# Side tiles moved to another pair of PSUM banks, and 16 instead of 10 idle matmuls in the opening

**Profile.** One profiled execution on the slowest core, in us unless ns is written; L12 is line 12 of the kernel. 1 busy time (PEld: TensorE's weight loads), 2 busy tenths in 40 slices (PEclk: granted clock), 3 DMA queues, 4 the chain that ended last, 5 costly groups with the idle time before them and its releaser, 6 DMA issues.

```text
span 1150.6 us, 15616 instructions; the slowest of 8 cores (1148.4 to 1150.6 us)
## 1 busy us (share of the span) xinstructions
PE 1121.4 (97%) x5582; PEld 546.4 (47%) x5690; DVE 528.0 (46%) x760; ACT 267.2 (23%) x442; POOL 156.5 (14%) x264
## 2 busy tenths in 40 slices
PE   8999999999999999999999999999999999999997
PEld 3455455444444444444455545554444444444444
DVE  2854555322248433412566545542222763442356
ACT  2223422111124333100022343212111343330000
POOL 4411200000013010200120120000000221000000
PEclk9999999999999999999999999999999999999999
DMA  9894775455566574764366439464443717444412
GB/s 153 142 172 122 151 140 94 59 81 83 92 94 112 89 115 82 116 107 73 74 130 145 102 82 187 80 102 60 76 66 57 128 38 116 86 74 79 81 61 91
DMA packets 49083, 114.85 MB, mean 100 GB/s; under 512 B 20720, under 2 KB 22256, under 8 KB 48496
## 3 DMA queue, kind: packets, MB, share of 16 engines
q0 software_dynamic: 25488, 88.09, 47.6%
q1 hardware_dynamic: 23520, 25.75, 8.0%
HBM read 189.33 MB, written 8.39 MB: 172 GB/s over the span
## 4 chain that ended last, share of the span: by engine, by line
PE 96%; issue 1%; ACT 1%; DVE 1%; DMA 1%; DVEq 0%; ACTq 0%; POOLq 0%
PE ps L299 63%; PE ps L576 19%; PE ps L465 5%; PE ps L550 5%; PE ps L313 3%; PE ps L405 1%; DMA regR<-xT 1%; PE ps L486 0%; ACT regQ L709 0%; ACT t L722 0%; PE ps L472 0%; DVE t L771 0%; DVE regQ L835 0%; PE ps L318 0%; DVE regP L779 0%
## 5 line engine op out<-in xcount | busy, mean ns | idle before, releaser
L299 PE MATMUL ps<-regR,ring 128*128 128x512 bf16 (+1 forms) x3016 | 604.7, 356 | 8.6 <-ACT t L722 5.4
L299 PEld LDWEIGHTS ps<-regR,ring 128*128 128x128 bf16 x3072 | 297.9, 98 | 299.0 <-issue 7.7
L576 PE MATMUL ps<-ring,regP 128*128 128x512 bf16 (+1 forms) x1035 | 220.3, 372 | 1.1
L1017 POOL DMA_DIRECT2D ring<-wblk x144 | 77.4, 542 | 713.6 <-PE ps L299 577.9
L576 PEld LDWEIGHTS ps<-ring,regP 128*128 128x128 bf16 x1056 | 103.3, 98 | 118.0
L299 PE MATMUL ps<-regP,ring 128*128 128x512 bf16 x628 | 143.1, 379 | 0.6
L941 DVE TENSOR_TENSOR regP<-t 128x512 bf16<-128x512 f32 x128 | 87.8, 692 | 118.2 <-ACT t L753 118.2
L901 DVE TENSOR_TENSOR t<-ps,t 128x512 f32<-128x512 f32 x64 | 44.1, 692 | 180.5 <-ACT t L735 180.5
L753 ACT ACTIVATE t<-ps 128x512 f32<-128x512 f32 x128 | 76.2, 597 | 138.4 <-PE ps L299 133.6
L299 PEld LDWEIGHTS ps<-regP,ring 128*128 128x128 bf16 x640 | 62.6, 98 | 75.5
L735 ACT ACTIVATE t<-ps,colv 128x512 f32<-128x512 f32 x64 | 43.8, 687 | 189.9 <-PE ps L299 189.9
(11 more groups left out here) (77 smaller groups left out, 587.2 us busy)
## 6 DMA issues: line engine op xcount, KB each, us to landing
ring<-wblk POOLq DMA_DIRECT2D x128, 512.0 KB, 7.4
bigW<-wbig POOLq DMA_DIRECT2D x4, 2048.0 KB, 21.7
regQ<-x SPq DMA_DIRECT2D x16, 512.0 KB, 4.6
y<-regQ SPq DMA_DIRECT2D x15, 512.0 KB, 2.6
ring<-wblk POOLq DMA_DIRECT2D x16, 384.0 KB, 8.3
regR<-xT POOLq DMA_DIRECT2D x16, 256.0 KB, 12.7
ring<-wfirst POOLq DMA_DIRECT2D x10, 128.0 KB, 12.0
t<-ln1g SPq DMA_DIRECT2D x2, 512.0 KB, 21.6
```

The lines of the kernel that those rows point to most:

```text
L299: i = e.matmul(ps[:, bank, o:o + n], lhsT=l, rhs=r, start=k == 0, stop=k == len(pairs) - 1)
L576: i = e.matmul(ps[:, bank, 0:n], lhsT=hid[:, fc, tt * 128:(tt + 1) * 128], rhs=W[:, k, c0:c0 + n], start=fc == 0, stop=fc == 31)
L1017: e.dma_start(out=ring[:, i % NS, 0:nk * ncol], in_=wb_d[b * 128:(b + 1) * 128, 0:nk * ncol]).then_inc(l_slot[i % NS], 16)
```

**Old kernel.**

- time, median of 3 runs: 1152.03 us (1151.85 to 1152.81)
- the profiled execution's own time: 1153.07 us
- its span (slowest core, core 4): 1150.6 us; all cores 1148.4 to 1150.6 us
- TensorE (PE) busy: 1121.4 us, 97% of the span
- VectorE (DVE) / ScalarE (ACT) / GpSimd (POOL) busy: 528.0 / 267.2 / 156.5 us
- chain of waits that ended last: PE 96%, issue 1%, ACT 1%, DVE 1%, DMA 1%
- granted TensorE clock, by core: 0.996 to 0.999

**Reference program.**

```python
p = x @ w_in                 # [B_A | C_A | H_A | U_B | V_B | GATE_A | GATE_B]
a = b_a * conv3(c_a * h_a, conv_w)                  # width 1536
v = layernorm(gelu(v_b))                            # width 1024
mixed = einsum('hij,bcjhd->bcihd', w_s, v) + b_s    # per head, chunks of 128 tokens
bb = gelu(u_b) * mixed
mix = (sigmoid(g_a) * (a @ w_pa) + sigmoid(g_b) * (bb @ w_pb)) @ w_o
x1 = layernorm(ALPHA * x + mix)
out = layernorm(ALPHA * x1 + relu(x1 @ w_ff1)**2 @ w_ff2)
```

**Modification.**

`side_bank` gives each side tile a bank pair. In slot 2 this is the pair of the thirds that the next third will use, and else 4/5, as before. The waits are rewritten to fit: a tile in slot 2 waits for the evictions of the second third instead of those of the side tile ahead of it; the first third of the next step, or the first Y group, waits for the eviction of the slot-2 tile. The gelu of `su` waits for one product of VectorE fewer. The opening has 16 idle matmuls in place of 10.

```diff
+V_AT = {tt: at for at, tt in V_SLOTS.items()}
+def side_bank(st, at):
+    ca, slot = at
+    return 2 * ((third_no(st, ca, 2) + 1) % 2) if slot == 2 else 4
...
-                    for _ in range(N_WARM):
+                    for _ in range(16):
                         e.matmul(ps[:, 7, :], lhsT=regP[:, 0:128], rhs=regP[:, 0:512], start=True, stop=True)
...                                     # PE, "third"
+                                elif i == 0 and ca - 1 in (5, 6, 7):
+                                    e.wait_ge(a_gv, st * 8 + V_SLOTS[ca - 1, 2] + 1)
+                                elif i == 0 and ca - 1 >= 8:
+                                    e.wait_ge((d_m, a_gu)[p], st * 16 + 4 * (ca - 1 - 8) + 3)
...                                     # PE, "v"
-                            if tt == 0:
+                            bank = side_bank(st, V_AT[tt])
+                            if V_AT[tt][1] == 2:
+                                e.wait_ge(a_c, third_no(st, V_AT[tt][0], 2))
+                                e.wait_ge(d_ch, third_no(st, V_AT[tt][0], 2))
+                            elif tt == 0:
...
-                                    i = e.matmul(ps[:, 4 + c, :], ...)
+                                    i = e.matmul(ps[:, bank + c, :], ...)
...                                     # PE, "su"
+                            at = (8 + h // 2, h % 2 * 2 + half)
+                            bank = side_bank(st, at)
...
+                            elif at[1] == 2:
+                                e.wait_ge(a_c, third_no(st, at[0], 2))
+                                e.wait_ge(d_ch, third_no(st, at[0], 2))
                             else:
-                                e.wait_ge(d_m, n)
+                                e.wait_ge(d_m, n - (at[1] == 3))
...
-                            if (h, half) != (0, 0):
-                                e.wait_ge(a_gu, n)
-                            group(5, ...)
+                            if (h, half) != (0, 0) and at[1] != 2:
+                                e.wait_ge(a_gu, n - (at[1] == 3))
+                            group(bank + 1, ...)
...                                     # PE, stage Y, oc == 0, "ya"
-                                e.wait_ge(*((a_c, third_no(st, 11, 2)), (d_ch, third_no(st, 11, 2)))[half])
+                                e.wait_ge((d_m, a_gu)[half], st * 16 + 15)
...                                     # ACT, "su"
-                            if st and n == 16:
+                            if n % 16 >= 2:
+                                e.wait_ge(d_bb, n - 1)
+                            elif st:
                                 e.wait_ge(d_hid, 64)
-                            elif n % 16:
-                                e.wait_ge(d_bb, n)
```

More of the change, by code:

```diff
@@ L464, in stage_a @@
                                 for c in range(2):
-                                    i = e.matmul(ps[:, 4 + c, :], lhsT=xT[:, kc, ts], rhs=bigW[:, kc, c * 512:(c + 1) * 512], start=kc == 0, stop=kc == 7)
+                                    i = e.matmul(ps[:, bank + c, :], lhsT=xT[:, kc, ts], rhs=bigW[:, kc, c * 512:(c + 1) * 512], start=kc == 0, stop=kc == 7)
                             i.then_inc(pe_v, 1)
@@ L485, in stage_a @@
                             for c in range(4):
-                                i = e.matmul(ps[:, 4, c * 128:(c + 1) * 128], lhsT=vn_sb[:, half * 4 + c, h * 128:(h + 1) * 128], rhs=wsTb[:, h, :], start=True, stop=True)
+                                i = e.matmul(ps[:, bank, c * 128:(c + 1) * 128], lhsT=vn_sb[:, half * 4 + c, h * 128:(h + 1) * 128], rhs=wsTb[:, h, :], start=True, stop=True)
                             i.then_inc(pe_s, 1)
@@ L489, in stage_a @@
                                 slot_ready(st, W_PLAN["U"][h // 2])
-                            if (h, half) != (0, 0):
-                                e.wait_ge(a_gu, n)
-                            group(5, [(U[:, kc, (h % 2) * 128:(h % 2 + 1) * 128], xT[:, kc, half * 512:(half + 1) * 512]) for kc in range(8)], pe_u)
+                            if (h, half) != (0, 0) and at[1] != 2:
+                                e.wait_ge(a_gu, n - (at[1] == 3))
+                            group(bank + 1, [(U[:, kc, (h % 2) * 128:(h % 2 + 1) * 128], xT[:, kc, half * 512:(half + 1) * 512]) for kc in range(8)], pe_u)
                 def stage_y(st):
@@ L708, in stage_a @@
                                 e.wait_ge(d_cc, 8)
-                            e.activation(out=rq[tt].rearrange("p (a b) -> p a b", a=2), in_=ps[:, 4:6, :], func=AF.Gelu_apprx_tanh).then_inc(a_gv, 1)
+                            e.activation(out=rq[tt].rearrange("p (a b) -> p a b", a=2), in_=ps[:, side_bank(st, V_AT[tt]):side_bank(st, V_AT[tt]) + 2, :], func=AF.Gelu_apprx_tanh).then_inc(a_gv, 1)
                             if tt:
@@ L717, in stage_a @@
                             e.wait_ge(pe_u, n + 1)
-                            if st and n == 16:
+                            if n % 16 >= 2:
+                                e.wait_ge(d_bb, n - 1)
+                            elif st:
                                 e.wait_ge(d_hid, 64)
-                            elif n % 16:
-                                e.wait_ge(d_bb, n)
-                            e.activation(out=t2[2 * (n % 2)][:], in_=ps[:, 5, :], func=AF.Gelu_apprx_tanh).then_inc(a_gu, 1)
+                            e.activation(out=t2[2 * (n % 2)][:], in_=ps[:, side_bank(st, (8 + h // 2, h % 2 * 2 + half)) + 1, :], func=AF.Gelu_apprx_tanh).then_inc(a_gu, 1)
                 def stage_y(st):
@@ L882, in stage_a @@
                             gu, m = t2[2 * (n % 2)], t2[2 * (n % 2) + 1]
+                            bank = side_bank(st, (8 + h // 2, h % 2 * 2 + half))
                             e.wait_ge(pe_s, n + 1)
@@ L885, in stage_a @@
                                 e.wait_ge(d_cc, 8)
-                            e.scalar_tensor_tensor(out=m[:].rearrange("p (c i) -> p c i", c=4), in0=ps[:, 4, :].rearrange("p (c i) -> p c i", c=4),
+                            e.scalar_tensor_tensor(out=m[:].rearrange("p (c i) -> p c i", c=4), in0=ps[:, bank, :].rearrange("p (c i) -> p c i", c=4),
                                                    scalar=colv[:, CV_VG + h:CV_VG + h + 1], in1=Cc[:, h:h + 1, :].broadcast_to([128, 4, 128]),
```

**Estimate beforehand.** The prediction took TensorE to bound the kernel where the change acts: 10.6 us from the bank pairs plus 1.8 us from the opening, 12.4 us off 1152.0 us, gave 1139.6 us, range 1137.5 to 1142.5 us.

**Outcome.** Change in run time: -1.2%.

The changed kernel took 1138.22 us (median of 4 runs, 1137.87 to 1138.59), the kernel before 1152.03 us on the same chip: a ratio of 0.9878, 95% interval 0.9859 to 0.9898. That is 13.8 us less; forecast were 12.4 us less.

The account below looks back on a forecast made before the run.

Parts of the forecast that it names:

- TensorE bounds stage A, so idle time that it loses comes off the end: Stage A: TensorE is busy 97% of the span, so idle time it loses there shortens the whole kernel.
- The pairs give 4 x 1.32 + 8 x 0.67 = 10.6 us: Slot-2 tiles: waits of 1.32 us before V tiles and 0.67 us before U groups all go, 10.6 us.
- The new hand-over of the thirds' banks is slack: Slot 2's bank pair: the spatial gate is read by 164.9 us, its successor comes only at about 168 us.
- The rival forecast: Thirds' bank hand-over stalls TensorE 1 us in each of 14 places, opening only starts later: about 1155 us; slower: 0.02.
- The idle matmuls end near 8.9 us, at 0.44 us each: Opening: six more idle matmuls at 0.44 us fill the gap; the first real one may come 0.2 us later.
- The first real matmuls then run at full speed: Opening: the first 39 real matmuls, at 0.295 us each before against 0.221 us later, no longer start at about half speed.
- Counting 1.8 us for the opening: Opening: 1.8 us gained of the 2.9 us lost, as inputs arrive hardly ahead of their use with DMA full.
- The 2.9 us of slow matmuls: Opening, from 8.62 us: TensorE's loss at about half speed, 39 matmuls x 0.074 us = 2.9 us.

**Why the prediction came out right, and where two of its terms were off.**

The main cause: TensorE no longer waits for ScalarE's eviction between two side tiles that adjoin on it. With the bank pairs alone the kernel took 1139.4 us against 1152.83 us before on the same chip; the stretch behind the first V matmul, where they act, shrank from 1080.1 to 1067.15 us. That is 13.0 of the 13.8 us measured for the whole change.

**"TensorE bounds stage A, so idle time that it loses comes off the end": right.** TensorE's busy share rose from 97% to 99%, and the waits of 5.6 and 5.4 us for ScalarE fell to none.

**"The pairs give 4 x 1.32 + 8 x 0.67 = 10.6 us": mechanism right, term too small; measured 13.0 us.** The forecast took the idle time in front of each waiting matmul. By starts, a V place gave 4.94 - 3.45 = 1.49 us and a U place 1.05 - 0.22 = 0.83 us, 0.16 us more each. A drawn matmul of 512 columns ends 0.379 us after its start, while in a stream the next starts 0.216 us after it. A gap drawn from end to start leaves out that overlap of 0.16 us, and 12 places make 2.0 us of it; a thirteenth wait, 0.28 us and its overlap, makes the rest. With the pair given to the gate and U tiles alone, the stretch shrank by 6.5 us: the starts say 6.6, the idle column 5.4. The Trainium skill, "TensorE: Matmul & The Clock Gate", sections "Single matmul latency" and "Back-to-back issue gap", has formulas at full clock that come to (398 + 512) / 2.4 = 379 ns for one matmul and 512 / 2.4 + 2.5 = 216 ns for the gap that it calls isolated; this case's trace agrees with both. For a sustained stream of weight loads and matmuls the second section has about 131 ns; the streams here, 32 matmuls in 7.07 us, run at 216 ns each, and the measurement decides.

**"The new hand-over of the thirds' banks is slack": right.** The eviction of the slot-2 gate tile (L907) starts at 159.34 us and lasts 0.74 us on VectorE, and its successor in that pair comes after two B groups and another side tile, near 162.0 us (160.23 us and eight matmuls of 0.216 us). TensorE's list of waits has nothing for it. The rival forecast, 1 us of stall in each of 14 places and 1155 us in all, did not occur.

**"The idle matmuls end near 8.9 us, at 0.44 us each": wrong.** On core 1 of the changed kernel the sixteen took 4.96 us, ended at 6.8 us and left a gap of 2.01 us: the clock rose while they ran. On core 3 they took 6.49 us. The forecast went by the ten of the slowest core, 4.42 us, in which the clock had not risen; on two other cores of that trace the ten took 4.01 and 3.80 us.

**"The first real matmuls then run at full speed": right, on every core.** In the first microseconds of the real work the kernel before had cores at 1.2 GHz, the changed kernel none. Core 3 of each (stretch, its length in us, share in which TensorE is busy and its matmuls, granted clock, DMA share, GB/s), before and then after:

```profile
core 3: us, PE busy (x), PEclk, DMA share, GB/s
9.00:10.00 1.00, 1.00 (x5) 0.78 1.07 160
10.00:11.00 1.00, 1.00 (x3) 0.50 0.91 140
11.00:12.00 1.00, 1.00 (x4) 0.50 1.05 138
```

```profile
core 3: us, PE busy (x), PEclk, DMA share, GB/s
9.00:10.00 1.00, 1.00 (x6) 1.00 0.95 145
10.00:11.00 1.00, 0.41 (x3) 1.00 1.05 153
11.00:12.00 1.00, 1.00 (x7) 1.00 1.12 170
```

With 10 idle matmuls five of eight cores were slow for a while behind the start of the real work, and all eight with the bank pairs alone, and with the pair of the gate and U tiles alone; with 16, in either kernel, none.

**"Counting 1.8 us for the opening": too much; about 0.5 us as the median of the cores, and 1.0 us on the slowest.** Two things made the term too large. The 2.9 us of slow matmuls was read from the slowest core, the worst of the eight; cores 0, 1 and 2 had none of it. And what TensorE gained it waited for again: with 16 idle matmuls every core waited for the first weights late in the opening, with 10 only two of eight did in the kernel before, and the chain that ended last runs through that transfer up to 28.7 us. The direct test: with 28 idle matmuls the real work began 1.5 us later than with 16 on the same chip and the first V matmul only 0.1 us later. The 16 idle matmuls alone gave a ratio of 0.9995 (0.9984 to 1.0005), no difference that those runs can tell from nothing.

So the time came out 1.4 us from the forecast because 2.4 us too little on one term met 0.8 to 1.3 us too much on the other. The total was in the range partly by luck: 13.0 us for the pairs with the 1.8 us forecast for the opening would have given 1137.2 us, below the range of 1137.5 to 1142.5 us. The share of its parts was not as told. What the idle matmuls give, between 0 and about 1 us, stays unmeasured to better than that.

**What to carry to other kernels.**

Where two tiles adjoin on the engine that bounds the kernel and share a buffer, look for any other buffer that is free at that moment: here the bank pair of the next step, at no cost in work or memory. Price such a wait by the distance between the starts of the two instructions, with and without a wait of the same kind nearby, and not by the idle time in front of the second: for the matmuls here the latter was 0.16 us short each time. And price a faster start only after asking what arrives when: once the clock was right, a start 1.5 us later cost 0.1 us, as TensorE had been waiting for transfers; and look at all cores, since the slowest one shows the worst case of such an effect.

**What the runs showed of the hardware.**

The clock of TensorE rose at another time on each core of one run, though all began their idle matmuls within 0.01 us: the sixteen took between 4.96 and 6.49 us. The Trainium skill, "TensorE: Matmul & The Clock Gate", section "What's actually happening", says that the throttled state is the default and that activity releases it; the traces agree. They show besides that a clock that had risen was lost again in the gap before the real work. On core 7 of the kernel before the ten idle matmuls took 3.80 us, so the last of them ran at 2.4 GHz, and TensorE then stood idle for 3.15 us; the real work, from 8.82 us on, began at 1.2 GHz:

```profile
1.87 3.80 PE L324 MATMUL ps<-regP 128*128 128x512 bf16 x10 [1.87 <-DVE regP L782]
```

```profile
core 7: us, PE busy (x), PEclk, DMA share, GB/s
9.00:10.00 1.00, 1.00 (x3) 0.50 1.05 168
10.00:11.00 1.00, 1.00 (x4) 0.50 1.21 168
```

With 16 idle matmuls the clock held through gaps of 2.01 us (core 1 of the changed kernel) and 2.32 us (core 4 with the 16 idle matmuls alone).

The granted clock's column can miss a slow stretch. Core 4 of the kernel before reads 1.00 from 9 to 15 us, but its matmuls are few, in the same view as above:

```profile
core 4: us, PE busy (x), PEclk, DMA share, GB/s
10.00:11.00 1.00, 1.00 (x4) 1.00 1.12 160
...
14.00:15.00 1.00, 1.00 (x4) 1.00 1.06 158
15.00:16.00 1.00, 1.00 (x6) 1.00 1.10 142
```

Four matmuls touch each microsecond up to 15 us and six after it, and the longest of them last 631 ns in place of 379: that is 1.2 GHz for 6 us behind the start of the real work. The durations tell what the column does not.
